# Feed-forward up products by Strassen's seven half-size products on one Trainium2 core

### Which function is being tuned?

```python
D_FF = 2816
def conv_ffn(x, w_up, w_conv, b_conv, w_down):
    h = causal_dwconv(x @ w_up, w_conv, b_conv)
    gate, val = jnp.split(h, 2, axis=-1)
    return (jax.nn.silu(gate) * val) @ w_down
...
for layer in range(DEPTH):
    ...
    h = h + conv_ffn(rmsnorm(h, ffn_norm_g[layer]), ffn_w_up[layer], ffn_conv_w[layer],
                     ffn_conv_b[layer], ffn_w_down[layer])
```

### Which lines change?

Seven products for 36 of the 44 up rows.

A row's gate and value tile, two halves of the contraction and two halves of the tokens make a 2 x 2 block product. From row 4 (counted from 0) of the first half of each stage on, and in all 11 rows of the second half, it is computed from seven block products (4 contraction tiles x 3 matmuls x 256 columns each) where the plain way has eight. The first four rows of each stage stay as they were. In each stage VectorE makes the needed sums of the normalized input once, during the plain rows, with ScalarE and GpSimd splitting them. For each row VectorE also makes three weight sums (one of 1024 columns, two of 512), the low part of one of them, and the sums of the seven results; ScalarE splits four weight parts (three of 1024 columns, one of 512) where two of 1024 were split, and copies one PSUM block out and another back in; GpSimd makes three low parts where it made two. The multiplication by the reciprocal root moves from the row to the input. Buffers are moved to make room. The core of the diff (`pe`, `ac` and `ve` are the queues of TensorE, ScalarE and VectorE):

```diff
+PLAIN = 4
+HT, HK = T // 2, KD // 2
+X11, X21, X22, T1, T3, T2, T4 = range(7)
+SEVENS = [(l, f, j) for l in range(2) for f in range(2) for j in range(FH) if f or j >= PLAIN]
...
+FORMS_AT = [[0], [1, 2], [3], []]
...
+        def seven(l, f, j):
+            u, gate, val = SEVENS.index((l, f, j)), f * FH + j, 2 * FH + f * FH + j
+            block = lambda half, m: [(f"up{l}", HK * half + k, m) for k in range(HK)]
+            while len(self.split) % UT:
+                self.split.append(None)
+            for i, part in enumerate(("A", "E", "C", "B")):
+                self.part[len(self.split) // UT + i] = (part, u)
+                self.pair_of[part, u] = len(self.split) // UT + i
+            weights = block(0, gate) + block(1, val) + ["summed"] * (2 * UT) + block(0, val) + block(1, gate)
+            tile(("ub", u), [("c12", u + 1)])
+            tile(("ua", u), [("c12", u + 1), ("c11", u + 1)], weights)
...
+        on_dve += [s for s, (part, _) in self.part.items() if part == "E"]
...
+            def seven(u):
+                l, f, j = SEVENS[u]
+                y, x = opened(("ub", u), True), opened(("ua", u), True)
+                r6, r3, r7 = (y[:, i * HT:(i + 1) * HT] for i in range(3))
+                r1, r4, r5 = (x[:, i * HT:(i + 1) * HT] for i in (0, 2, 3))
+                def multiply(part, half, form, r, onto=False):
+                    s = plan.pair_of[part, u]
+                    lows(s)
+                    for k in range(HK):
+                        if SEVENS[u][1:] == (0, PLAIN):
+                            pe.wait_ge(sem("zlo" if form in (X11, X21, X22) else "ztl"), HK * l + k + 1)
+                        c = slice((HK * half + k) * P, (HK * half + k + 1) * P)
+                        stat = (w4hi[:, c], w4lo[:, c]) if part == "E" else (whi[:, plan.ring[s], c], wlo[:, plan.ring[s], c])
+                        last = product(r, stat, (Zhi[:, form, k, :], Zlo[:, form, k, :]), k == 0 and not onto, k == HK - 1, onto)
+                    return last
+                multiply("A", 0, X11, r1).then_inc(sem("f1"), 1)
+                multiply("A", 1, T4, r4).then_inc(sem("fa"), 1)
+                multiply("E", 0, T2, r6).then_inc(sem("fv"), 1)
+                multiply("C", 0, T3, r7)
+                multiply("C", 1, T1, r5).then_inc(sem("fq"), 1)
+                pe.wait_ge(sem("fV"), u + 1)
+                done(multiply("B", 0, X22, r3), ("ub", u))
+                pe.wait_ge(sem("c1"), u + 1)
+                done(multiply("B", 1, X21, r1, True), ("ua", u))
...
+            def forms_high(l, k):
+                y, z = C2[:, k % 2, :, :], HK * l + k
+                ac.wait_ge(sem("zy"), 2 * z + 2)
+                act(Zhi[:, X11, k, :], y[:, 0, 0:HT], ACT.Copy, sem_name="zh")
+                act(Zhi[:, X21:X22 + 1, k, :], y[:, 1, :].rearrange("p (i t) -> p i t", i=2), ACT.Copy, sem_name="zh")
+                ac.wait_ge(sem("zt"), 3 * z + 3)
+                act(Zhi[:, T1:T4 + 1, k, :], Tf[k % 2], ACT.Copy, sem_name="zth")
+                forms_at.append((converted[0], l, k))
...
+            def val_part(u):
+                l, f, r = SEVENS[u]
+                j, c = (2 * l + f) * FH + r, (2 + f) * FH + r
+                ac.wait_ge(sem("c2"), u + 1)
+                if j >= 3:
+                    ac.wait_ge(sem("hf"), hf_of(j - 3))
+                act(cv[:, j % 3, 1, :], C2[:, u % 2, 1, :], ACT.Identity, v_(f"ffn_b{l}", c), v_(f"ffn_w{l}", 88 + c), "ca")
+            def gate_part(u):
+                l, f, r = SEVENS[u]
+                j, c, n = (2 * l + f) * FH + r, f * FH + r, plan.index[("ua", u)]
+                ac.wait_ge(sem("psum"), n + 1)
+                act(C2[:, u % 2, 0, 0:HT], PS[plan.slot[n]][:, 0:HT], ACT.Copy, sem_name="c11")
+                ac.wait_ge(sem("c12"), u + 1)
+                act(cv[:, j % 3, 0, :], C2[:, u % 2, 0, :], ACT.Identity, v_(f"ffn_b{l}", c), v_(f"ffn_w{l}", 88 + c), "ca")
+            def first_part(u):
+                n = plan.index["ua", u]
+                ac.wait_ge(sem("f1"), u + 1)
+                if u:
+                    ac.wait_ge(sem("fV"), u)
+                act(held_r1, PS[plan.slot[n]][:, 0:HT], ACT.Copy, sem_name="c1")
...
+                    for r in range(0 if f else PLAIN, FH + 1):
+                        before, now, after = ((l, f, r + i) in SEVENS for i in (-1, 0, 1))
+                        u = SEVENS.index((l, f, r - 1)) + 1 if before else SEVENS.index((l, f, r))
+                        ends = plan.pair_of["B", u if now else u - 1]
+                        if before:
+                            gate_part(u - 1)
+                        up_to(ends if now else ends + 3)
+                        if now:
+                            first_part(u)
+                            up_to(ends + 1)
+                        if before:
+                            silu(u - 1)
+                            high(Fhi[:, r - 1, :])
+                        if now:
+                            up_to(ends + 3 if after else ends + 2)
+                            val_part(u)
...
+            def forms(l, k):
+                y, t, z = C2[:, k % 2, :, :], Tf[k % 2], HK * l + k
+                if z > 1:
+                    need(("zh", 2 * z - 2), ("ztl", z - 1))
+                made = [mark(STTi(y[:, i, :], X[:, k + HK * i, :], v_(f"ffn_g{l}", k + HK * i), rstd[:, 0:T], MUL, MUL), "zy")
+                        for i in range(2)]
+                need(*made)
+                x12 = y[:, 0, HT:T].rearrange("p (o t) -> p o t", o=1).to_broadcast([P, 2, HT])
+                x11 = y[:, 0, 0:HT]
+                x11_22 = bass.AP(x11.tensor, x11.offset, [x11.ap[0], [T + HT, 2], [1, HT]])
+                need(mark(TTi(t[:, 0:2, :], x12, x11_22, SUB), "zt"))
+                need(mark(TTi(t[:, 2, :], y[:, 1, HT:T], t[:, 0, :], SUB), "zt"))
+                need(mark(TTi(t[:, 3, :], y[:, 1, 0:HT], t[:, 2, :], SUB), "zt"))
+            def forms_low(l, k):
+                y = C2[:, k % 2, :, :]
+                need(("zh", 2 * (HK * l + k) + 2))
+                two = y[:, 1, :].rearrange("p (i t) -> p i t", i=2)
+                tt(Zlo[:, X11, k, :], y[:, 0, 0:HT], Zhi[:, X11, k, :].bitcast(fp32), SUB)
+                tt(Zlo[:, X21:X22 + 1, k, :], two, Zhi[:, X21:X22 + 1, k, :].bitcast(fp32), SUB, "zlo")
...
+            def sum_13(u):
+                a, b = raw_of("A", u), raw_of("B", u)
+                if u:
+                    need(plan.low_sem[plan.pair_of["C", u - 1]])
+                w21 = b[:, 0:T].rearrange("p (o t) -> p o t", o=1).to_broadcast([P, 2, T])
+                mark(TTi(sum13.rearrange("p (o t) -> p o t", o=2), w21, a.rearrange("p (o t) -> p o t", o=2), ADD), "s13")
+            def sum_2(u):
+                if u:
+                    need(plan.low_sem[plan.pair_of["E", u - 1]])
+                need(("s13", u + 1))
+                mark(TTi(sum2[:, :], sum13[:, 0:T], raw_of("A", u)[:, T:2 * T], ADD), "s2")
+            def sum_4(u):
+                need(("s2", u + 1))
+                b = raw_of("B", u)
+                mark(TTi(b[:, 0:T], sum2[:, :], b[:, T:2 * T], ADD), "s4")
+            def sum_2_low(u):
+                need(("whi", plan.pair_of["E", u] + 1))
+                tt(w4lo[:, :], sum2[:, :], w4hi[:, :].bitcast(fp32), SUB, "wld")
...
+            def first_sum(u):
+                _, y = regions(u)
+                need(("fv", u + 1), ("c1", u + 1))
+                mark(TTi(vacc, y[:, 0:HT], held_r1, SUB), "fV")
+            def middle_sums(u):
+                x, y = regions(u)
+                need(("fq", u + 1), ("fV", u + 1))
+                q = mark(TTi(qacc, vacc, y[:, T:T + HT], ADD), "fQ")
+                mark(TTi(wacc, vacc, x[:, T + HT:2 * T], ADD), "fW")
+                need(q)
+                both = qacc.rearrange("p (o t) -> p o t", o=1).to_broadcast([P, 2, HT])
+                mark(TTi(C2[:, u % 2, 1, :].rearrange("p (i t) -> p i t", i=2), both,
+                         x[:, T:2 * T].rearrange("p (i t) -> p i t", i=2), ADD), "c2")
+            def last_sum(u):
+                _, y = regions(u)
+                need(("psum", plan.index["ub", u] + 1), ("fW", u + 1))
+                mark(TTi(C2[:, u % 2, 0, HT:T], y[:, HT:T], wacc, SUB), "c12")
+            def taps(u):
+                l, f, r = SEVENS[u]
+                j = (2 * l + f) * FH + r
+                need(("ca", 2 * j + 2), ("c12", u + 1))
+                for n, (back, part) in enumerate([(1, 1), (1, 0), (2, 1), (2, 0)]):
+                    if n > 1:
+                        need(("conv", 4 * j + n - 1))
+                    c = (part * 2 + f) * FH + r
+                    y = cv[:, j % 3, part, back:T]
+                    mark(STTi(y, C2[:, u % 2, part, 0:T - back], v_(f"ffn_w{l}", 44 * (2 - back) + c), y, MUL, ADD), "conv")
+            def gated(u):
+                l, f, r = SEVENS[u]
+                j = (2 * l + f) * FH + r
+                need(("conv", 4 * j + 4), ("se", j + 1))
```

(148 more changed lines are left out.)

96 lines of the change are left out of this document (79 added, 17 removed).

### Where does the old version spend its time?

How to read it: one execution, slowest core, us unless ns; L and a number is a source line. 1 busy time by engine, 2 the same in 40 slices (tenths; PEclk the granted TensorE clock), 3 DMA queues, 4 the chain that set the end, 5 groups by cost and what they waited for, 6 DMA issues and landing times.

```text
span 1994.6 us, 29273 instructions
## 1 busy us (share of the span) xinstructions
PE 1904.1 (95%) x11647; PEld 1572.4 (79%) x11647; DVE 1078.8 (54%) x1511; ACT 894.8 (45%) x1239; POOL 660.5 (33%) x286
## 2 busy tenths in 40 slices
PE   5999999998989999989899999999999999999997
PEld 4888888886877888778657888888888788888886
DVE  5223777775267656858985551354535655513544
ACT  4444777776246445463334441344322344423432
POOL 1323232234211111143314444443444434444433
PEclk8999999998999999999999999999999999999999
DMA  8221112123111111132202323223323223232321
GB/s 304 69 69 48 57 57 104 54 74 140 53 60 54 45 53 54 54 105 65 84 22 85 106 88 103 95 95 96 95 95 95 85 84 106 87 104 95 95 96 53
DMA packets 48823, 168.71 MB, mean 85 GB/s; under 512 B 5552, under 2 KB 7856, under 8 KB 48688
## 3 DMA queue, kind: packets, MB, share of 16 engines
q1 hardware_dynamic: 46384, 162.03, 24.8%
q10 hardware_dynamic: 2304, 4.81, 0.7%
HBM read 164.72 MB, written 2.10 MB: 84 GB/s over the span
## 4 chain that ended last, share of the span: by engine, by line
PE 59%; DVE 8%; ACT 2%; issue 1%; DMA 0%; POOL 0%; ACTq 0%; DVEq 0%
PE ps L575 19%; PE ps L576 18%; PE ps L577 18%; DVE wS L2162 1%; DVE X L1640 1%; DVE wS L1634 1%; ACT sq L1112 1%; PE ps L892 1%; DVE tab_tmp L1634 1%; PE ps L825 0%; DVE sp L1634 0%; DVE tmp L1634 0%; DVE acc L1634 0%; DVE tmp L1640 0%; DVE hf L1634 0%
## 5 line engine op out<-in xcount | busy, mean ns | idle before, releaser
L1618 POOL TENSOR_TENSOR wlo<-raw,whi 128x1024 fp32r<-128x1024 f32 x241 | 586.5, 2446 | 1096.5 <-ACT whi L1094 1096.5
L1094 ACT ACTIVATE whi<-raw 128x1024 fp32r<-128x1024 f32 x251 | 258.5, 1056 | 506.0 <-PE ps L577 495.6
L575 PE MATMUL ps<-Ahi,whi 128*128 128x512 f32 (+1 forms) x784 | 309.4, 395 | 12.4 <-POOL wlo L1618 5.2
L577 PE MATMUL ps<-Ahi,wlo 128*128 128x512 f32 (+1 forms) x784 | 305.6, 390 | 0.0
L576 PE MATMUL ps<-Alo,whi 128*128 128x512 f32 (+1 forms) x784 | 304.3, 388 | 0.0
L575 PEld LDWEIGHTS ps<-Ahi,whi 128*128 128x128 f32 x784 | 148.5, 189 | 47.2 <-issue 7.1
L1634 DVE TENSOR_TENSOR ps<-ps,rstd 128x1024 f32<-128x1024 f32 (+1 forms) x60 | 69.7, 1161 | 210.4 <-PE ps L577 179.2
L576 PEld LDWEIGHTS ps<-Alo,whi 128*128 128x128 f32 x784 | 148.4, 189 | 31.7 <-issue 0.5
L577 PEld LDWEIGHTS ps<-Ahi,wlo 128*128 128x128 f32 x784 | 148.3, 189 | 31.8
L1640 DVE SCALAR_TENSOR_TENSOR cv<-ps,vec,cv 128x511 f32<-128x511 f32 (+1 forms) x176 | 131.9, 749 | 70.6 <-ACT cv L1112 66.0
L575 PE MATMUL ps<-Fhi,whi 128*128 128x512 f32 (+1 forms) x427 | 166.5, 390 | 2.8 <-DVE Flo L1634 2.8
(11 more groups left out here) (296 smaller groups left out, 3884.7 us busy)
## 6 DMA issues: line engine op xcount, KB each, us to landing
raw<-in_units SPq DMA_DIRECT2D x299, 512.0 KB, 3.6
X<-in_xT SPq DMA_DIRECT2D x4, 512.0 KB, 9.6
X<-in_xT ACTq DMA_DIRECT2D x4, 512.0 KB, 5.1
out_xT<-X SPq DMA_DIRECT2D x8, 256.0 KB, 2.3
CX<-in_ctxT SPq DMA_DIRECT2D x4, 256.0 KB, 9.7
acc<-in_rope ACTq DMA_DIRECT2D x1, 384.0 KB, 3.1
gmw<-in_gmw ACTq DMA_DIRECT2D x1, 384.0 KB, 3.5
bs<-in_bs ACTq DMA_DIRECT2D x1, 384.0 KB, 4.2
```

The source lines that it names most:

```text
L575: nc.tensor.matmul(out, sh, mh, start=first, stop=False)
L577: return nc.tensor.matmul(out, sl, mh, start=False, stop=last)
L1094: nc.scalar.activation(whi[:, s % CONV, :], raw[:, c % RAW, :], ACT.Copy).then_inc(sem("whi"), 1)
L1618: nc.gpsimd.tensor_tensor(wlo[:, s % CONV, :], raw[:, plan.unit_at[("split", s)] % RAW, :], whi[:, s % CONV, :].bitcast(fp32), ALU.subtrac ...
```

### How long did it take before?

| what | value |
|---|---|
| measured time, median of 3 | 1993.69 us (1991.33 to 1995.39) |
| profiled execution: span (the only time it has) | 1994.6 us |
| TensorE matmul busy | 1904.1 us, 95%, 11647 instructions |
| TensorE weight load busy | 1572.4 us, 79% |
| VectorE busy | 1078.8 us, 54%, 1511 instructions |
| ScalarE busy | 894.8 us, 45% |
| GpSimd busy | 660.5 us, 33%, 286 instructions |
| mean granted TensorE clock | 0.983 |

### What was predicted before the run?

TensorE was taken to bound both feed-forward stages. From 1993.7 us, 38 saved by TensorE, 11 given back by VectorE's longer rows and 10 lost at the switch gave 1976.7; predicted 1976 us, range 1957 to 1998.

### Faster or slower?

Run time went up by 9.9%.

The changed kernel takes 2194.45 us (median of 4 runs, 2189.68 to 2195.69) beside 1994.54 us of the kernel before: a ratio of 1.0987, 95% interval 1.0959 to 1.1015. It is 10% slower. The forecast was 1976 us.

What follows compares the result with a forecast made beforehand.

Steps and rivals of the forecast that it cites:

- TensorE's saving: Seven-product rows: 84 short matmuls, 9.9 us, against 48 long ones, 10.97; 1.07 us saved each, 38 us over 36.
- VectorE's row: In seven-product rows VectorE's work grows from 5.6 to about 10 us; rows of 10.2 give back 11 us in all.
- The switch: From plain to seven-product rows, VectorE's input forms and weight sums delay TensorE: 4 to 7 us per stage, 10 altogether.
- The strongest way to the other side: VectorE, every sum waiting on another engine, paces rows at 11.2 us; with the switch 2012 us; slower had 0.15.

### Why was the prediction wrong?

The main cause: on this chip a VectorE instruction that reads two SBUF operands does not run beside a GpSimd instruction that reads SBUF. One waits for the other to end. The change moved the taps' source from PSUM to SBUF, added three weight sums and a low part with two SBUF inputs to VectorE, and gave GpSimd three instructions a row in place of two. With GpSimd's part of the seven-product rows cut to 8 of 1024 columns (a probe, as it leaves out most of these low parts) and all else as changed, the kernel took 1995.74 us in place of 2194.45, a ratio to the kernel before of 0.9993 in place of 1.0987: practically all that the change cost. VectorE's time for the same 157 instructions in eleven rows fell from 159.60 to 95.38 us. In the changed kernel itself, the 69 of 144 taps that start while a GpSimd instruction runs take 1.25 to 2.91 us, and the other 75 take 0.736 to 0.754.

**TensorE's saving (38 us): right in size, but not reached.** The forecast took 0.118 us for a matmul of 256 columns and 9.9 us for a row of 84. Without the collision (GpSimd's part cut as above) eleven rows of 924 matmuls took 105.86 us, 0.115 a matmul and 9.62 us a row, against 10.97 for a plain one. Its 36 rows took 355.8 us, where 36 plain ones take 394.9: 39 us saved. In the changed kernel VectorE, not TensorE, set the pace, so none of it came through.

**VectorE's row ("about 10 us in place of 5.6", so rows of 10.2): the step that failed.** As a sum of VectorE's own work it was not too low: without the collision VectorE was busy 95 us in eleven rows, 8.7 a row, and TensorE set the pace. But the prices came from instructions that did not have to wait for GpSimd: taps that read one operand from PSUM (747 to 753 ns in all 176, though 168 of them start while a GpSimd instruction runs), and a 512-column product at a moment when GpSimd had just ended. After the change a tap took 736 to 2911 ns, 1.76 us on average, and the split of the activations 2.04 us in place of about 0.7. A row took 15.3 us, not 10.2. Laying the two engines' exclusive times one after the other gives this size: four taps (3.0), the 1024-column sum (1.22), two more sums, a low part, the gate product and the split (5 x 0.69) are 7.7 us of two-input work, and three low parts of GpSimd at 2.4 us are 7.2: 14.9 us, an estimate from these rows. It is a rough one: with the taps' source back in PSUM it gives 4.7 + 7.2 = 11.9 us, where 13.2 were measured, and with the low part of the weight sum moved to GpSimd (1.3 us there) 7.0 + 8.5 = 15.5, where 15.0 were. The forecast added up each engine alone, saw 10 and 7.2, and put the wait between the two at nothing.

The Trainium skill says this on the page "SBUF — State Buffer", section "Who interferes with whom": a DVE instruction with two SBUF inputs contends with a GpSimd instruction that reads SBUF, since its second input comes through a read interface that the two share. The traces agree: of VectorE's sums of results those with one operand in PSUM kept their 0.68 and 0.41 us, and the taps did so again (736 to 751 ns) once the result sums were kept in PSUM.

The trace of the kernel before had it already, in lines that the forecast did not rest on. Groups of VectorE's instructions there, from 1050 us on:

```profile
L1640 DVE SCALAR_TENSOR_TENSOR tmp<-cv,vec,tmp 128x511 f32<-128x511 f32 x8 | 17.6, 2201 | 0.3
...
L1640 DVE SCALAR_TENSOR_TENSOR tmp<-cv,vec,tmp 128x510 f32<-128x510 f32 x8 | 6.0, 749 | 0.3
```

They are the same operation with both tensors in SBUF, in another stage: 2201 ns on average for one and 749 for the one behind it. Seven of the eight longer ones start while a GpSimd instruction runs and take 2.4 us; the eighth, at 1572.15 us, meets none and takes 0.75, as do all of 510 columns.

**The switch ("4 to 7 us per stage"): mis-sized.** It was 23.3 us per stage. Two things were missing. The collision is 6.6 us of it: with all of GpSimd's low parts narrowed from the first feed-forward stage on, the time from the second plain row to the first seven-product row fell from 56.2 to 49.6 us, where three plain rows take 32.9. (To the end of VectorE's last input form, for which TensorE waits next, it fell from 61.7 to 50.4 us.) In what is left, VectorE spent 8.4 us idle between its instructions, waiting for ScalarE's bias, SiLU and high parts; the forecast had added up VectorE's work as if it never waited. The rest is the work that was forecast, and a start that the norm delays by 4.6 us. TensorE's own waits in this stretch name GpSimd's weight parts; with the next row's weights converted ahead of the input forms the time did not fall (2196.78 us), and TensorE waited 8.1 us for the last form instead. So the name at a wait told where the chain was felt, not what made it. With all of GpSimd's low parts narrowed the whole change came to 1983.78 us, ratio 0.9931, inside the range that was forecast around 1976.

**The strongest way to the other side (VectorE paces the rows at 11.2 us, 2012 us): right engine, wrong size and wrong reason.** It spoke of waits on other engines' results. In the four stretches that hold only seven-product rows VectorE was busy 97% of the time by the record, at 15.3 us a row; its waiting lies within the instructions.

**Which engine makes the low part of the weight sum makes no difference that shows.** The change gave this 512-column low part to VectorE; with GpSimd making it the kernel took 2192.95 us in place of 2194.45: 0.7 us less two-input work on VectorE, 1.3 us more of GpSimd that other instructions run into.

**What did not cause it.** TensorE's granted clock was 0.82 to 0.86 as a mean over each of these four stretches, with TensorE idle a fifth of the time between products. Without the collision it was 1.00 over eleven rows with the same matmuls, so it followed from the waits. GpSimd's low parts did not come late to TensorE in these rows either: it waited for VectorE's first sum of results in all 36 (109.0 us), and for GpSimd six times, only at the switches (36.9 us).

### What carries over to other kernels?

Before work moves to VectorE, note for each of its instructions how many inputs lie in SBUF, and add GpSimd's time to that of the two-input ones: in this kernel a pipelined row came out near that sum (14.9 us estimated and 15.0 measured; within 1.3 us in two other runs), whatever each engine's share said. An input left in PSUM takes an instruction out of this sum (here the kernel gained 60 us by it for four taps a row), but GpSimd's instructions then meet the next two-input ones. A group whose minimum and median are low and whose maximum is several times as high (here 736, 753 and 2911 ns) may be waiting within its busy time: ask for the spread, not the mean, and price an instruction from a moment at which the other engine is at work.

### What did the runs show of the hardware that had not been expected?

The wait stands inside the waiting instruction's recorded duration, so it counts as busy time: VectorE's 68% held some 219 us of waiting (1486.4 us busy against 1267.7 with GpSimd's part in the rows narrowed). It works both ways: a GpSimd instruction of 8 columns, 0.20 us elsewhere, took 1.41 us beside a VectorE sum of two SBUF operands. `scalar_tensor_tensor` waits in the same way as `tensor_tensor` (up to 2911 ns for a 750 ns tap). And with the taps' source moved to SBUF in the kernel before, four taps took 2.6 us longer in a row and the time did not change (ratio 1.0, 0.9979 to 1.0021), as TensorE still set the pace.
